# Earlier emptying of the q/k/v banks, and later requests for raw B and C, in a hybrid state-space, attention and expert block

**Profile.** How to read it: one execution, slowest core, us unless ns; L and a number is a source line. 1 busy time by engine, 2 the same in 40 slices (tenths; PEclk the granted TensorE clock), 3 DMA queues, 4 the chain that set the end, 5 groups by cost and what they waited for, 6 DMA issues and landing times.

```text
span 661.2 us, 8103 instructions
## 1 busy us (share of the span) xinstructions
PE 592.0 (90%) x3283; PEld 332.9 (50%) x3283; DVE 221.0 (33%) x544; ACT 121.6 (18%) x289; POOL 71.8 (11%) x87
## 2 busy tenths in 40 slices
PE   3999798999999999999999965999999787888774
PEld 2887246545555554444444644655555444445341
DVE  3649798820022221232202353121221111111117
ACT  2320374001633324100001220011111000001100
POOL 9300000400000000000000001011111111110115
PEclk9999899999999999999999975999999999988987
DMA  9928005892101121121595176799999999999976
GB/s 236 242 82 315 13 21 172 89 178 70 52 24 53 63 64 63 64 74 52 201 423 234 44 288 258 285 414 418 420 419 418 419 419 420 420 419 421 399 251 247
DMA packets 47036, 151.52 MB, mean 229 GB/s; under 512 B 6043, under 2 KB 24011, under 8 KB 34704
## 3 DMA queue, kind: packets, MB, share of 16 engines
q1 hardware_dynamic: 39088, 136.32, 53.6%
q0 software_dynamic: 6272, 11.71, 7.8%
q10 hardware_dynamic: 1632, 2.88, 1.4%
HBM read 142.13 MB, written 16.74 MB: 240 GB/s over the span
## 4 chain that ended last, share of the span: by engine, by line
PE 63%; DMA 17%; DVE 13%; SPq 3%; issue 3%; ACT 1%; DVEq 0%; POOLq 0%; ACTq 0%
PE bank L1478 30%; PE bank L1793 11%; DMA slot<-in_w_expert_gate 9%; PE bank L1715 8%; DMA slot<-in_w_expert_up 5%; PE bank L1819 3%; DVE slot L1070 3%; DMA xr<-in_x 2%; DVE slot L1077 2%; PE bank L1773 1%; SPq L512 1%; PE bank L1646 1%; DVE xr L1441 1%; SPq L516 1%; PE bank L1486 1%
## 5 line engine op out<-in xcount | busy, mean ns | idle before, releaser
L1478 PE MATMUL bank<-hT,ring 128*128 128x512 f32 x256 | 113.1, 597 | 0.0
L1793 PE MATMUL bank<-slot,gates 128*64 128x256 f32 x480 | 81.2, 414 | 3.4 <-DMA slot<-in_w_expert_gate 2.0
L1478 PEld LDWEIGHTS bank<-hT,ring 128*128 128x128 f32 x256 | 47.6, 190 | 57.9 <-issue 57.8
L1793 PEld LDWEIGHTS bank<-slot,gates 128*64 128x64 f32 x480 | 48.1, 149 | 34.2 <-issue 15.3
L662 POOL DMA_INDIRECT xs<-normed_rows,early x16 | 16.2, 1015 | 397.3 <-DVE early L1378 278.6
L1715 PE MATMUL bank<-ring,gates 128*128 128x512 f32 x128 | 55.6, 592 | 0.0
L1413 DVE SCALAR_TENSOR_TENSOR gates<-bank,early,gates 128x256 f32<-128x256 f32 x16 | 7.7, 484 | 142.8 <-ACT gates L903 130.2
L1478 PE MATMUL bank<-ring,hT 128*128 128x256 f32 x192 | 43.9, 391 | 1.5 <-DMA ring<-in_w_in 1.5
L1478 PE MATMUL bank<-slot,ring 128*128 128x512 f32 x96 | 42.8, 593 | 0.0
L1478 PEld LDWEIGHTS bank<-ring,hT 128*128 128x128 f32 x192 | 37.6, 197 | 7.2 <-issue 1.8
L1793 PE MATMUL bank<-ring,gates 128*64 128x256 f32 x160 | 39.9, 407 | 0.0
(11 more groups left out here) (284 smaller groups left out, 704.2 us busy)
## 6 DMA issues: line engine op xcount, KB each, us to landing
slot<-in_w_expert_gate SPq DMA_DIRECT2D x17, 1024.0 KB, 23.1
slot<-in_w_expert_up SPq DMA_DIRECT2D x17, 1024.0 KB, 25.5
slot<-in_w_expert_down SPq DMA_DIRECT2D x17, 1024.0 KB, 29.2
ring<-in_w_in SPq DMA_DIRECT2D x13, 1024.0 KB, 10.4
ring<-in_w_expert_down SPq DMA_DIRECT2D x10, 1024.0 KB, 29.2
free<-in_w_expert_gate SPq DMA_DIRECT2D x5, 1024.0 KB, 29.2
free<-in_w_expert_up SPq DMA_DIRECT2D x5, 1024.0 KB, 29.2
ring<-in_w_expert_gate SPq DMA_DIRECT2D x5, 1024.0 KB, 26.1
```

Of the source, the lines that this page charges most:

```text
L1478: ins = pe.matmul(dst, lhsT, rhs, start=(n == 0), stop=(n == len(pairs) - 1))
L1793: ins = pe.matmul(gu[u % 2][r, up * DE:(up + 1) * DE], xeT[:, u % 2, k, r], w[h][:, up, k, :], start=(k == 0), stop=(k == KD - 1))
```

**Starting point.**

| what | value |
|---|---|
| median of the timed runs | 661.86 us |
| the profiled execution's own time | 663.05 us |
| its span | 661.2 us |
| TensorE matmul busy | 592.0 us (90%) |
| VectorE, ScalarE, GpSimd busy | 221.0, 121.6, 71.8 us |
| TensorE granted clock, mean; in 62 to 75 us; in 75 to 84 us; in 84 to 114 us | 0.956; 0.95; 0.88; 1.00 |
| DMA engines' share, 5 to 20 us | 1.00 to 1.09 |
| TensorE busy in 62 to 75 us, in 100 to 107 us | 8.62 of 13 us, 5.62 of 7 us |
| VectorE busy in 84 to 107 us | 22.35 of 23 us |

**Reference program.**

```python
h = rms_norm(x, g_mix)                       # x: 512 tokens x 1024, float32
proj = h @ w_in                              # 1024 x 3328
u_ssm, q, k, v, gate_logits = split(proj)    # 512, 512, 128, 128, 2048 columns
q = partial_rope(rms_norm(q, q_norm)); k = partial_rope(rms_norm(k, k_norm))   # by head
ssm_y  = s5_branch(u_ssm, lambda, log_step, B, C, d, w_glu, b_glu)   # B: 32 x 64 x 16, C: 32 x 16 x 64
attn_y = sliding_window_sink_attention(q, k, v, sinks)
g = sigmoid(gate_logits)
merged = g[0] * (ssm_y @ w_ssm_proj) + g[1] * (attn_y @ w_attn_proj)
x = x + merged @ w_out
x = x + hierarchical_moe(rms_norm(x, g_ffn))   # 4 groups x 8 experts, two per token
```

**Patch.** ScalarE now copies out all four of `("qkv", 8)` to `("qkv", 11)` before the first square; before, each copy was followed by its tile's square. GpSimd now waits for the first load of ring buffer 0 (the first w_in block) and for the last x tile ahead of the six requests for raw B and C; the small parameters come after those in its stream, as before.

```diff
@@ block.gpsimd
             pool.memset(zeros, 0.0).then_inc(pool_set, 1)
             with nc.allow_non_contiguous_dma("small parameters"):
+                pool.wait_ge(ring_in[0], 16)
+                pool.wait_ge(x_in[TT - 1], 16)
                 for dst, src in bc:
                     pool.dma_start(dst, src).then_inc(bc_in, 16)
                 pool.wait_ge(pool_set, 2)
@@ block.scalar
             qkv_out(7)
             for tt in range(TT):
                 qkv_out(8 + tt)
+            for tt in range(TT):
                 read_out(act, ("qkv", 8 + tt))
                 if tt:
                     act.wait_ge(sum_done, tt)
                 act.activation(sqk, qkv[:, tt, 0:640], ACT.Square).then_inc(sq_done, 1)
```

**Estimate beforehand.** The start was taken as bound by TensorE's transposes and first token product, later by VectorE's chain; -1.5 + 0.5 gave about -1 us, carried to the end. It predicted 660.6 us, between 657.8 and 663.2.

**Outcome.** The edit hardly moved the run time (-0.45%).

The kernel after takes 659.20 us (median of 20 runs, 657.31 to 661.55), the kernel before 661.95 us (median of 20 runs, 660.81 to 664.83): a ratio of 0.9955, 95% interval 0.9946 to 0.9964, or 2.75 us less. The profiled run after took 660.12 us with a span of 658.3 us; the one before 663.05 us and 661.2 us. The rows of before are the earlier trace rows.

The account below looks back on a forecast made before the run.

Parts of the forecast that it names:

- The forecast's own sum: Whole kernel: 1.5 us won at the start, 0.5 us lost at the late transposes, about -1 us carried to the end.
- its slow case: Pause ahead of 107.41 us halves the clock for some 6 us of work; about 665.5 us; slower by over 0.5%: 0.06.
- DMA time taken by raw B and C: At the start: moving B and C behind the x tiles brings first block and last two x tiles some 4 us sooner.
- The size of the early start: At the first token product: only 15.33 - 13.85 = 1.5 us usable, as TensorE is then held by its own transposes.
- What follows the start: To 61 us TensorE, sine and parameter chain move up 1.5 us; B and C arrive long before 45 us.
- ScalarE's half brings nothing: At the last three u products: the 4.38 us wait goes, but VectorE's copy still sets the transposes at 107.41 us; no gain.
- The longer pause costs about 0.5 us: Ahead of 107.41 us: TensorE waits longer for VectorE's copy, slowing the short transposes behind; counted as +0.5 us.

**Why the prediction was right in direction and too small.**

**Main cause.** The gain comes from GpSimd's later requests for raw B and C, which let the first w_in block and the last two x tiles arrive sooner and start TensorE's unbroken run of products earlier. With those two waits alone (GpSimd's half of the change) the kernel took 0.9959 of the time before (0.9943 to 0.9975, 659.79 us); with both halves 0.9955 (0.9946 to 0.9964, 659.20 us); with ScalarE's new order alone 1.0034 (1.0020 to 1.0048, 664.11 us). The forecast was 660.6 us, 1.3 us less than the 661.86 us before; 2.75 us less were measured. The forecast's own sum, -1.5 + 0.5, gives about 660.9 us, and its slow case (1.5 us won and 6 us lost) 666.4 us and not the 665.5 that it named.

**DMA time taken by raw B and C.** It was foretold that their requests hold back the first block and the x tiles by some 4 us. The trace bears it out: the squares of the third and fourth x tile started at 16.60 and 18.59 us before and at 11.31 and 12.61 us after, and the DMA engines, full in both, moved 133 GB/s before and 409 after in 8 to 11 us. The first block was what the first product waited for at 15.33 us before, and it was there by 13.20 us after.

**The size of the early start: the term that missed.** Only 1.5 us of it was expected to count, the pause between the end of the transposes of x tile 1 (13.85 us) and the first product (15.33 us), with those transposes left at their old time. Where the u products of the state-space input begin the lead was 3.18 us in the whole change and 2.58 us with GpSimd's two waits alone. In the whole change it is made of three parts. The first product started 2.13 us earlier, since the first x tile was there 0.44 us sooner too (ScalarE's first square at 4.53 against 4.97 us) and the transposes ahead of it moved up. It ran 0.57 us shorter (5.00 against 5.57 us), and behind it the third x tile was ready without a wait, which with faster transposes gave the last 0.49 us. The shorter product is a matter of the clock: in it matmuls start some 0.43 us apart up to the trace's first entry of the granted clock (19.14 us before, 16.00 after) and 0.22 us apart behind that. This part holds some luck, as that entry lies anywhere from 15.86 to 17.23 us in the five kernels whose requests were held.

**What follows the start.** That the lead passes through the token products, ScalarE's sines and VectorE's parameter chain was right: VectorE's copy near 106.67 us came 3.19 us earlier, no less than the u products. B and C, requested from 13.27 us on, kept nobody waiting.

**ScalarE's half brings nothing.** Beside GpSimd's two waits this was right (0.9955 with it, 0.9959 without). TensorE's wait of 4.38 us inside the u products went, a wait of 2.69 us came ahead of the fourth, and VectorE's copy still set when the last transposes go on. Alone, the new order made the kernel slower by about 2 us.

**The longer pause costs about 0.5 us.** TensorE waits for VectorE's copy ahead of the last transposes, and arriving earlier it waits longer. In the profile of the whole change that cost 1.67 us at first: the pause grew from 1.79 to 3.30 us, the granted clock of 102 to 108 us was 0.73 instead of 1.00, and the lead fell from 3.19 to 1.52 us at the state products. But 1.37 us came back at the router, where sixteen products took 1.95 us against 3.32. Filling the pause with products for nobody took the half clock away there, and the kernel got no faster: 0.9978 of the time before, against 0.9955 without the fill. So the pause is not what the time hangs on, and the 0.5 us is not seen in it.

**What stays open.** Which half wins the time is shown; how much of the lead reaches the end is not. When GpSimd waited only for x tile 1 the u products led by 2.55 us, as with its two waits alone, yet the kernel took 0.9984 of the time before (0.9971 to 0.9997, 660.67 us) against 0.9959, with intervals that overlap. ScalarE's new order alone is 0.34% slower than before, and it stays 0.28% slower when its pause is filled; with GpSimd's waits beside it no such loss is seen. The profile with the filled pause places that loss late: its rank product (behind the router, 396.50 us before) is 0.68 us ahead of the kernel before, its first expert product (410.83 us before) 0.29 us behind, as TensorE waited 6.24 us and not 5.25 for the gathered token rows, and its end 1.0 us behind. No run here shows what sets that wait, or that it differs so in every execution.

**What to carry to other kernels.**

Requests that nobody needs for tens of microseconds belong behind the loads that the first products wait for, even from another queue: here that alone was worth some 2.5 us. Read the gain where the engine's unbroken work begins, not from the one wait that the profile names, for other tiles and the speed of the first products move with it. An engine that gets ahead of another that sets the pace only waits longer, as TensorE did for VectorE's copy, and a stretch at half clock that appears or goes in one profile has to be followed to the end of the span before it is counted as gain or loss.

**What was not expected of the hardware.**

VectorE's scaling of 128x1024 elements took 1.48 us instead of 0.78 while GpSimd issued the requests for raw B and C, in the kernel that held them only until x tile 1. The Trainium skill ("SBUF — State Buffer", section "SBUF: two separate sides") describes a port pair that VectorE and GpSimd share as an exclusive lock; the trace agrees in that VectorE was slower beside GpSimd's requests, and no run here shows that a port was the reason. Before the change GpSimd issued the requests for the skip weights (L630) beside the same scaling, which took 0.78 us.

Raw B and C took DMA time only about 5 us after GpSimd began to request them: its queue's first packet started at 11.57 us for a request at 6.63 us in that kernel, at 6.97 for 1.96 before the change and at 18.50 for 13.27 after it.

The first eight transposes take 1.94 us in the profiles before and after, and later ones 1.04 to 1.16; the first product takes 4.25 to 6.30 us in the eight profiles, and the next one 3.62 in all of them. The granted clock reads 1.00 in these first microseconds, but the trace has no entry of it there: its first, 1.00, lies inside the first product, at 15.86 to 17.23 us in the five kernels with GpSimd's requests held and at 19.14 to 20.80 in the other three. Up to it matmuls start twice as far apart as behind it, so by their spacing TensorE ran there at the lower of its two levels, whatever that row reads.

In the later stretches the record shows two levels, 1.00 and 0.50, and values between them only in slices that hold both; the Trainium skill says the same of the clock's states, 2.4 and 1.2 GHz ("TensorE: Matmul & The Clock Gate", section "What's actually happening"). Where the half level fell differed from profile to profile: with no half clock behind VectorE's copy the sixteen router products took 3.32, 2.99, 1.95, 2.21 and 2.74 us in five profiles, and with it 1.95 in all three.
